# Conditioning in column blocks, with the query products accumulated block by block

### Which function is being tuned?

```python
ada = (c @ w_ada[l] + b_ada[l])[:, None, :]          # 6 x 1024 columns
sh1, sc1, g1, sh2, sc2, g2 = jnp.split(ada, 6, axis=-1)
h = x * (1.0 + sc1) + sh1
proj = h @ w_in[l]
q, k, v, qi, ki, wi, fl = jnp.split(proj, split_at, axis=-1)
# indexer of mixer A: qi is 8 heads of 64, ki 64 wide, wi 8 wide
rel = relu(einsum('bthd,bsd->bths', qi, ki))
score = einsum('bths,bth->bts', rel, wi) * 64 ** -0.5   # causal, then top 128 keys
# mixer D: bias from cumsum(log_sigmoid(fl + b_forget))
# four mixers, gates h @ w_merge_gate, w_out, layer norm, then a 16-expert MoE
```

### What does the change do?

The shift and scale columns are loaded, summed and applied in three blocks, of 512, 256 and 256 columns of each (h chunks 0 to 3, 4 and 5, 6 and 7). The four query chunks are loaded behind the first block, and the other two blocks behind them. The products of w_x and of the four query chunks are taken block by block; each of the five accumulates in a PSUM bank of its own (0 and 4 to 7), so XT_BANKS is shortened. The query weights get high and low tiles of their own (in the room of mask_t, the arena and bc), the masks are loaded last, after the query products, and the first mixer's four chunks are loaded once the low parts of the query weights are made. The high parts of h chunks 4 to 7 are made on ScalarE instead of VectorE. Waits for masks and forget rows move to where they are first used.

```diff
-PJ0 = 6
+PJ0 = 2
...
-XT_BANKS = [0, 1, 2, 4, 5, 6, 7, 1]
+XT_BANKS = [1, 2, 6, 7, 1, 2, 1, 2]
+BLOCKS = ((0, 4), (4, 6), (6, 8))
...
-        ada1_w = part(0, 64).rearrange("p (m k n) -> p m k n", m=2, k=KC)
+        ada1_w = [part(at, 2 * kb).rearrange("p (k m n) -> p k m n", k=KC, m=2)
+                  for at, kb in ((0, 16), (16, 8), (32, 8))]
...
+        qi_hi = [nc.alloc_sbuf_tensor_at(f"qi_hi{i}", [P, KC, P], F32R,
+                                         offset=mask_at + 4096 * i if i < 3 else arena_at + 52 * 1024) for i in range(CH0)]
+        qi_lo = [nc.alloc_sbuf_tensor_at(f"qi_lo{i}", [P, KC, P], F32R, offset=bc_at + 4096 * i) for i in range(CH0)]
...
-            def ada1_load(i):
-                m, k = divmod(2 * i, KC)
-                src = w_ada[:, k:k + 2, m * D:m * D + D]
-                sp.dma_start(ada1_w[:, m, k:k + 2], src).then_inc(ada1_in[i], 16)
-
-            for i in range(5):
-                ada1_load(i)
+            def ada1_load(b, i):
+                first, stop = BLOCKS[b]
+                for m in range(2):
+                    src = w_ada[:, 2 * i:2 * i + 2, m * D + P * first:m * D + P * stop]
+                    sp.dma_start(ada1_w[b][:, 2 * i:2 * i + 2, m], src).then_inc(ada1_in[b][i], 16)
+
+            for i in range(KC // 2):
+                ada1_load(0, i)
             sp.dma_start(tokens[:], x_dram).then_inc(x_in, 16)
-            for i in (5, 6, 7):
-                ada1_load(i)
             sp.wait_ge(w_x_zero, 1)
             for row, off, n in ((0, OFF_KI, DH), (ROW_F, OFF_WI + IH, HPM), (ROW_W, OFF_WI, IH)):
                 sp.dma_start(w_x[:, :, row:row + n], w_in[:, :, off:off + n]).then_inc(qi_in, 16)
             sp.dma_start(b_f, a["b_forget"].rearrange("o h -> h o")).then_inc(qi_in, 16)
 
-            def qi_load(i):
+            for i in range(CH0):
+                sp.wait_ge(ada1_s, i + 1)
                 raw_load(i, w_in[:, :, OFF_QI + P * i:OFF_QI + P * i + P])
-
-            sp.wait_ge(ada1_s, KC // 2)
-            for i in range(CH0):
-                qi_load(i)
-            sp.wait_ge(ada1_s, KC // 2 + 2)
+            sp.wait_ge(ada1_s, KC)
+            for b in (1, 2):
+                for i in range(KC // 2):
+                    ada1_load(b, i)
+            sp.dma_start(rows_dram[0:2], a["alibi"][1:3]).then_inc(rows_out, 16)
+            sp.dma_start(rows_dram[3], a["alibi"][0]).then_inc(rows_out, 16)
+            for j in range(RING):
+                sp.wait_ge(lo_r, j + 1)
+                chunk_load(j, 1)
+            sp.wait_ge(ada1_s, 2 * KC)
             ada_load(2, 0)
             ada_load(2, 1)
-            sp.wait_ge(ada1_s, 2 * KC)
-            sp.dma_start(mask_t[:], a["masks"].rearrange("m p n -> p m n")).then_inc(masks_in, 16)
-            sp.dma_start(rows_dram[0:2], a["alibi"][1:3]).then_inc(rows_out, 16)
-            sp.dma_start(rows_dram[3], a["alibi"][0]).then_inc(rows_out, 16)
+            sp.wait_ge(ada1_s, 3 * KC)
+            sp.wait_ge(rows_out, 32)
+            row_load(0, 0)
+            row_load(0, 1)
             sp.wait_ge(pj_free[0], 1)
             for lo in (0, DH):
                 sp.dma_start(kiT[lo:lo + DH, :], x_t[0:DH, :]).then_inc(ki_in, 16)
-            sp.wait_ge(rows_out, 32)
-            row_load(0, 0)
-            row_load(0, 1)
             sp.wait_ge(fg_step, 7)
             for i in range(ST):
                 sp.dma_start(rows_dram[2, :, OFF[i]:OFF[i + 1]], fgs[:, 2, 0:P * i + P]).then_inc(forget_out, 16)
-
-            for j in range(RING):
-                sp.wait_ge(pj_full, 3 + j)
-                chunk_load(j, 1)
+            sp.wait_ge(qi_full, CH0)
+            sp.dma_start(mask_t[:], a["masks"].rearrange("m p n -> p m n")).then_inc(masks_in, 16)
...
             def turn_x(k):
+                if k >= 4:
+                    pe.wait_ge(h_ready, k - 3 if k < 6 else k - 1)
                 for t in range(ST):
                     mm = pe.transpose(xt[k][:, t * P:t * P + P], tokens[:, t, k * P:k * P + P], eye[:])
                 mm.then_inc(xt_full, 1)
 
+            def ada1_columns(b):
+
+                first, stop = BLOCKS[b]
+                pe.wait_ge(ada1_s, KC * (b + 1))
+                for m in range(2):
+                    for c in range(stop - first):
+                        col = KC * m + first + c
+                        at = P * ((stop - first) * m + c)
+                        mm = pe.matmul(sc_ps[1][:, col:col + 1], ada_sum[b][:, at:at + P], ones[:, 0:1], start=True, stop=True)
+                mm.then_inc(ada1_c, 1)
+
+            def x_product(b):
+
+                for k in range(*BLOCKS[b]):
+                    pe.wait_ge(h_ready, k + 1)
+                    mm = pe.matmul(pj[0][0:ROWS_X, :], w_x[:, k, :], h32[:, k, :], start=(k == 0), stop=(k == KC - 1))
+                return mm
+
+            def qi_product(i, b):
+
+                pe.wait_ge(lo_r, i + 1)
+                for k in range(*BLOCKS[b]):
+                    pe.wait_ge(h_lo_r, k + 1)
+                    ps = banks[4 + i]
+                    pe.matmul(ps[:], qi_hi[i][:, k, :], h_hi[:, k, :], start=(k == 0), stop=False)
+                    pe.matmul(ps[:], qi_hi[i][:, k, :], h_lo[:, k, :], start=False, stop=False)
+                    mm = pe.matmul(ps[:], qi_lo[i][:, k, :], h_hi[:, k, :], start=False, stop=(k == KC - 1))
+                return mm
+
+            ada1_columns(0)
             pe.wait_ge(x_in, 16)
-            for k in range(KC - 1):
+            for k in range(6):
                 turn_x(k)
-            for m in range(2):
-                pe.wait_ge(ada1_s, KC * (m + 1))
-                mm = columns(sc_ps[1], ada_sum[:, m], KC * m)
-            mm.then_inc(ada1_c, 1)
-            pe.wait_ge(h_ready, 2)
-            turn_x(KC - 1)
-
             pe.wait_ge(qi_in, 64)
-            for k in range(KC):
-                pe.wait_ge(h_ready, k + 1)
-                mm = pe.matmul(pj[0][0:ROWS_X, :], w_x[:, k, :], h32[:, k, :], start=(k == 0), stop=(k == KC - 1))
-            mm.then_inc(pj_full, 1)
+            x_product(0)
+            for i in range(CH0):
+                if i == CH0 - 1:
+                    ada1_columns(1)
+                qi_product(i, 0)
+            x_product(1)
+            turn_x(6)
+            turn_x(7)
+            for i in range(CH0):
+                if i == CH0 - 1:
+                    ada1_columns(2)
+                qi_product(i, 1)
+            x_product(2).then_inc(pj_full, 1)
+            qi_product(0, 2).then_inc(qi_full, 1)
+            qi_product(1, 2).then_inc(qi_full, 1)
             pe.wait_ge(pj_free[0], 1)
             for t in range(ST):
                 mm = pe.transpose(pj[1][:, t * NX:t * NX + NX], soft[ROW_F:ROWS_X, 5, t * P:t * P + P],
                                   eye[ROW_F:ROWS_X, ROW_F:ROWS_X])
             mm.then_inc(pj_full, 1)
+            qi_product(2, 2).then_inc(qi_full, 1)
+            qi_product(3, 2).then_inc(qi_full, 1)
...
-            pe.wait_ge(h_lo_r, KC)
-            for i in range(CH0):
-                pe.wait_ge(lo_r, i + 1)
-                split_product(take(2 + i), i).then_inc(pj_full, 1)
-
-            pe.wait_ge(pj_free[0], 3)
-            pe.wait_ge(pj_free[1], 3)
+            pe.wait_ge(qi_out, CH0)
             pe.wait_ge(ki_in, 32)
-            pe.wait_ge(ada1_r, 1)
+            pe.wait_ge(ada1_r, len(BLOCKS))
...
-            act.wait_ge(ada1_r, 1)
-            for k in range(KC):
-                act.wait_ge(xt_full, k + 1)
-                act.activation(h32[:, k, :], banks[XT_BANKS[k]][:], ACT.Identity, bias=ada_c[:, 0, k:k + 1],
-                               scale=ada_c[:, 1, k:k + 1]).then_inc(h_ready, 1)
+            def h_block(b):
+                act.wait_ge(ada1_r, b + 1)
+                for k in range(*BLOCKS[b]):
+                    act.wait_ge(xt_full, k + 1)
+                    act.activation(h32[:, k, :], banks[XT_BANKS[k]][:], ACT.Identity, bias=ada_c[:, 0, k:k + 1],
+                                   scale=ada_c[:, 1, k:k + 1]).then_inc(h_ready, 1)
+                    if b:
+                        act.wait_ge(h_ready, k + 1)
+                        act.activation(h_hi[:, k, :], h32[:, k, :], ACT.Copy).then_inc(h_hi_late, 1)
 
             def high(chunks, j):
 
                 act.wait_ge(raw_in[j % RING], 4 * chunks + 16)
                 act.activation(whi[:, j % RING], raw[:, j % RING], ACT.Copy).then_inc(hi_r, 1)
 
-            high(0, 0)
-            high(0, 1)
+            h_block(0)
+            for i in range(CH0):
+                act.wait_ge(raw_in[i], 16)
+                act.activation(qi_hi[i][:], raw[:, i], ACT.Copy).then_inc(hi_r, 1)
+            h_block(1)
+            h_block(2)
+            high(CH0, 0)
+            high(CH0, 1)
...
-                act.wait_ge(pj_full, 3 + i)
-                act.activation(qiT[:, i, :], pj[i % 2][:], ACT.Copy).then_inc(pj_free[i % 2], 1)
-                high((i + 2) // RING * RING, i + 2)
```

(92 more changed lines are left out.)

### What did one profiled run look like?

The page is one execution under the profiler, slowest core; times in us unless marked ns, Lnnn a source line. Parts: engine busy times, 40 slices in busy tenths (PEclk is TensorE's granted clock), DMA queues, the critical chain, the costliest instruction groups (busy, mean ns, idle before and its releaser), DMA issues.

```text
span 1006.6 us, 11651 instructions
## 1 busy us (share of the span) xinstructions
PE 894.7 (89%) x4015; PEld 649.5 (65%) x4015; DVE 562.0 (56%) x951; ACT 436.3 (43%) x718; POOL 325.1 (32%) x192
## 2 busy tenths in 40 slices
PE   1798999999999999999999996189999999999950
PEld 0574777787778877787776554166676676677620
DVE  4735854558454954412443456646766766666527
ACT  0324344543545254624452111456666666756411
POOL 0241435476446736484545012510000000000066
PEclk9786899999999999999999997589999999999985
DMA  8940246435552656434645716659999999999352
GB/s 349 290 127 22 72 150 232 154 104 165 179 198 83 177 162 218 130 112 151 210 139 199 258 78 216 244 207 327 384 383 385 383 378 387 388 371 375 118 184 108
DMA packets 131880, 221.40 MB, mean 220 GB/s; under 512 B 8608, under 2 KB 70388, under 8 KB 131592
## 3 DMA queue, kind: packets, MB, share of 16 engines
q1 hardware_dynamic: 124792, 195.83, 56.4%
q10 hardware_dynamic: 4752, 16.78, 4.2%
q0 software_dynamic: 2304, 8.39, 2.3%
HBM read 206.01 MB, written 23.15 MB: 228 GB/s over the span
## 4 chain that ended last, share of the span: by engine, by line
PE 67%; issue 10%; POOL 8%; DVE 7%; DMA 3%; ACT 3%; SPq 0%; POOLq 0%; DVEq 0%; ACTq 0%
PE bank L843 11%; PE bank L577 7%; PE bank L579 6%; PE bank L578 6%; PE bank L815 6%; PE bank L817 6%; PE bank L816 6%; PE bank L719 6%; PE bank L597 2%; POOL arena L1512 2%; DMA arena<-in_w_ada 2%; POOL wlo L1489 2%; PE bank L664 2%; PE bank L805 2%; POOL arena L1521 1%
## 5 line engine op out<-in xcount | busy, mean ns | idle before, releaser
L1489 POOL TENSOR_TENSOR wlo<-arena,whi 128x1024 fp32r<-128x1024 f32 x68 | 163.6, 2410 | 268.0 <-ACT whi L893 268.0
L577 PE MATMUL bank<-h_hi,whi 128*128 128x512 f32 x480 | 193.5, 403 | 5.2 <-DVE h_lo L1091 2.1
L579 PE MATMUL bank<-h_hi,wlo 128*128 128x512 f32 x480 | 188.8, 393 | 0.0
L578 PE MATMUL bank<-h_lo,whi 128*128 128x512 f32 x480 | 188.7, 393 | 0.0
L843 PE MATMUL bank<-arena,bc 128*128 128x512 f32 x256 | 114.3, 600 | 0.8 <-DVE bc L1401 0.8
L577 PEld LDWEIGHTS bank<-h_hi,whi 128*128 128x128 f32 x480 | 91.4, 190 | 27.5 <-issue 5.8
L1577 POOL DMA_INDIRECT arena<-y_slots,slot_i x8 | 7.6, 956 | 304.3 <-DMA y_slots<-soft 302.4
L579 PEld LDWEIGHTS bank<-h_hi,wlo 128*128 128x128 f32 x480 | 91.2, 190 | 19.7
L578 PEld LDWEIGHTS bank<-h_lo,whi 128*128 128x128 f32 x480 | 91.5, 191 | 17.7
L817 PE MATMUL bank<-w_lo,hs_hi 128*128 128x512 f32 x256 | 101.2, 395 | 0.0
L1174 DVE CUSTOM_DVE_ANT_0 soft<-bank,arena 128x128 f32<-128x128 f32 (+3 forms) x64 | 28.7, 486 | 121.8 <-issue 121.7
(11 more groups left out here) (187 smaller groups left out, 1497.0 us busy)
## 6 DMA issues: line engine op xcount, KB each, us to landing
arena<-in_w_exp_gate SPq DMA_DIRECT2D x16, 2048.0 KB, 10.7
arena<-in_w_exp_up SPq DMA_DIRECT2D x16, 2048.0 KB, 10.3
arena<-in_w_exp_down SPq DMA_DIRECT2D x16, 2048.0 KB, 10.2
arena<-in_w_ada SPq DMA_DIRECT2D x32, 512.0 KB, 4.8
arena<-in_w_merge_gate SPq DMA_DIRECT2D x32, 512.0 KB, 3.8
arena<-in_w_in SPq DMA_DIRECT2D x28, 512.0 KB, 4.0
arena<-row_bias SPq DMA_DIRECT2D x16, 640.0 KB, 5.3
arena<-in_w_ada SPq DMA_DIRECT2D x8, 1024.0 KB, 12.3
```

What stands on the lines that cost most here:

```text
L577: pe.matmul(ps[:], whi[:, slot, k, :], h_hi[:, k, :], start=(k == 0), stop=False)
L578: pe.matmul(ps[:], whi[:, slot, k, :], h_lo[:, k, :], start=False, stop=False)
L579: mm = pe.matmul(ps[:], wlo[:, slot, k, :], h_hi[:, k, :], start=False, stop=(k == KC - 1))
L1489: pool.tensor_tensor(wlo[:, slot], raw[:, slot], whi[:, slot].bitcast(F32), ALU.subtract).then_inc(lo_r, 1)
```

### What were the times without the change?

| | |
|---|---|
| median of three runs (lowest, highest) | 1008.26 us (1006.06, 1008.35) |
| the profiled execution | 1008.45 us, span 1006.6 us |
| TensorE matmul busy | 894.7 us, 89% |
| VectorE / ScalarE / GpSimd busy | 562.0 / 436.3 / 325.1 us |
| mean granted TensorE clock | 0.938 |
| 0 to 30 us: TensorE busy, DMA share | 7.43 us, 0.92 |
| 30 to 53 us: TensorE busy, clock | 14.97 us, 0.67 |
| 53 to 82 us: TensorE busy, clock | 26.09 us, 0.91 |
| 82 to 102 us: TensorE busy, clock | 19.91 us, 0.51 |

### What did the forecast say?

Serial stages ahead of the first mixer product bound the kernel; query products from 28 us, ending near 61 to 62, forget gates near 65, 27 us of scores, mixer near 92, 13 us earlier: 995 us, range 990 to 1002.

### Faster or slower?

New time over old: 0.9959, so close to no change.

The changed kernel takes 1003.16 us (median of seven runs, 1001.78 to 1003.80) against 1007.40 us before (1005.79 to 1008.35) in the same runs. The ratio is 0.9959, 95% interval 0.9947 to 0.9971: faster by 4.2 us, where 13 were forecast, and 1.2 us above the upper bound of the range.

A forecast was written before the change was run, and what follows sets the result against it.

The forecast's parts named there:

- The stages ahead of the first mixer product: Up to 105.3 us: all conditioning columns land, then modulation and low parts of h, query products and scores, one after another.
- The query products were pulled forward: Before the scores: the first query product can start near 28 us instead of 52.6, once half as much must land first.
- The forget-gate chain does take over: VectorE's forget-gate chain, which had much slack, ends near 65 us, and VectorE begins the scores only then.
- Two terms of the sum: Ahead of the scores: 1 to 2 us of waits for h blocks, and 10.3 us from w_x product to forget-gate chain's end.
- the second half of w_ada: Loads during the query products: it lands by 40 us, which TensorE's work hides.
- the rest of the sum: From 28 us: 24.8 query products, 5 w_x products, 3 column products and late transposes; end near 61 to 62; mixer near 92.
- GpSimd's 2.8 us per low part: Ahead of the query products: low parts on GpSimd cost 2.8 us each.
- The masks were forecast to land near 72 us: At the scores: masks, issued behind the forget-gate chain, land near 72 us, just when the first eight score rows need them.
- The way to the slower side: Query products: low clock, 96 matmuls at 0.43 us, 41 us; w_x products stall, masks late: 1012 us; slower 0.04.

### Why the prediction had the direction right and the size wrong

**The main cause of the outcome.** The change starts the query products at 30.1 us instead of 52.6, because only half of the shift and scale columns has to land first, and the products end 11.8 us earlier (65.7 against 77.45). Only 5.05 us of that reach the first mixer product, because on the new path VectorE is held up beside GpSimd twice. With GpSimd's work taken out of both places the kernel took 991.76 us instead of 1003.16, so this cost 11.4 us, more than the whole shortfall of 8.2 us against the 995 us that were forecast. That kernel leaves work out; a complete one, with the forget-gate chain behind the scores, took 996.46 us.

**What was right.** The stages ahead of the first mixer product bound the kernel there. The query products were pulled forward nearly as far as forecast at their start (near 28 forecast, 30.1 measured; the first four chunks of h were there at 26.6, not at 22). The shift passes whole to the end: in all six profiled executions the part behind the first mixer product takes 900.2 to 901.7 us. The forget-gate chain does take over, as forecast, though by another link: the forecast had VectorE begin the scores late, and in the trace TensorE's first score product waits for ScalarE's copies of the query products, which stand in program order behind ScalarE's part of the gates.

**The step that failed: what VectorE's work costs beside GpSimd.** Two terms of the sum were too small for this reason. The prediction had TensorE's work hide the second half of w_ada, with 1 to 2 us of waits for the blocks of h in all, so that the w_x product would end near 55; TensorE waited 4.19 us at one place, and the product ended at 59.6. And it gave 10.3 us from the end of the w_x product to the end of the forget-gate chain, the distance it had before; it became 14.9 (59.6 to 74.5). Before the change that distance held 3.2 us in which VectorE was still at the low parts of h, and then 7.20 us of the chain's own, with GpSimd idle. The chain's own part was 12.96 us after it. In the changed kernel the sums and the chain both run beside GpSimd:

- The sums of block 1, the shift and scale columns for h chunks 4 and 5. GpSimd makes four low parts in 10.56 us from 27.6 on, and the two sums of VectorE that fall beside the last two of them take 2.70 us instead of 0.76. The sums ended 4.25 us later than in the kernel where GpSimd's four operations were cut to one column in 128 (TensorE's column products at 43.03 against 38.78). TensorE idled 4.19 us, and its clock, 1.00 from 30 to 39 us, was granted at 0.84 from 39 to 50 (at 0.69 in two other kernels' executions with gaps of 4.41 and 4.44 us, at 1.00 in the two with gaps of 0.91 and 0.82). So TensorE's work did not hide the second half, although within the sums no transfer was late. With the low parts cut the w_x product ended at 54.5 us, as forecast, and the kernel took 998.19 us, 4.97 less.
- The forget-gate chain. Two low parts for the mixer (4.95 us from 60.12) and the clearing of mixedT (3.50 us from 65.02) lie on its first three operations: 7.33 us instead of 1.57, or 5.76 lost, the whole of the chain's growth. With GpSimd kept quiet there the kernel took 998.41 us, 4.75 less. With the chain moved behind the scores and the masks loaded ahead of it, and all work done, it took 996.46 us.

With both places undisturbed the w_x product ended at 54.6 us and the query products at 60.6 (61 to 62 forecast; the terms given for it add up to 61.8 to 62.8), and the mixer began at 89.79 us, where 92 was forecast. So the rest of the sum held. It came out a little too cautious because the first score product did not wait for the end of VectorE's chain, as the forecast had it: there it began at 63.06 us, and that chain ended at 64.0.

Something smaller was overlooked: VectorE's chain begins at 61.51, though the w_x product had ended at 59.6. ScalarE's copy of that product stands behind two high parts of the mixer's weights (1.90 us from 59.09). No run moved them, so what this costs is not shown.

The Trainium skill, page "SBUF — State Buffer", section "Who interferes with whom", states the rule behind this: VectorE and GpSimd share a pair of ports; a VectorE instruction with two SBUF inputs contends with a GpSimd instruction that reads SBUF, but not with one that only writes; one in a 2-port mode contends with GpSimd as well, whoever issues first has the shared pair for its whole instruction, and the other blocks. The traces agree: the two-input sum took 2.70 us beside the low parts, of which four took 10.56 us, and a VectorE clearing beside the mixer's low parts kept its 1.34 us in the kernel with the forget chain last. The one-input operation on 4 partitions took 3.26 us beside a clearing of 3.50 us that only writes; by the rule it ran in a 2-port mode, which no row shows.

**The signs were in the trace of before.** The low parts of h were one row of its chain, 9.12 us for eight operations. The group of that line in the kernel before (shortest, median and longest in ns, first and last start in us):

```profile
L1091 DVE TENSOR_TENSOR h_lo<-mixedT,h_hi x8: 677/681/2835, 43.4 to 51.9; 128x512 fp32r<-128x512 f32 x8
```

The median is 0.68 us, the longest 2.84, and GpSimd's first two low parts ran beside them from 44.0 to 49.6 us. Eight times 0.68 is 5.4; by the runs above, the other 3.7 us are VectorE held up beside GpSimd. The prediction used GpSimd's 2.8 us per low part as a rate and never asked what VectorE did in that time. The rate itself was one beside VectorE: with VectorE idle a low part took 2.39 us. A second sign stood at the start of the scores, on the chain of waits (start us, us, kernel before):

```profile
79.07 2.34 POOL L1489 TENSOR_TENSOR wlo<-arena,whi 128x1024 fp32r<-128x1024 f32 x1 [3.04 <-ACT whi L893]
...
79.40 2.16 DVE L1123 TENSOR_SCALAR arena<-soft,wi_t 128x256 f32<-128x256 f32 x1 [19.61 <-ACT soft L914]
```

The same operation takes 0.35 us in the changed kernel, where GpSimd is idle at that point.

**A smaller miss.** The masks were forecast to land near 72 us, just when needed. They are issued behind the forget rows, whose chain ended at 74.5, so they landed at 83.5 and VectorE waited 2.14 us. The kernel with the masks loaded ahead did not wait, and there it took 25.91 us from the first score product to the mixer instead of 26.74, so by this comparison the wait cost about 0.8 us. It was not tried by itself.

The way to the slower side, in which TensorE stays at its low clock through the query products at 0.43 us each, did not occur: from 30 to 39 us they ran at 0.23 us each; there the low clock came only after the gap of 4.19 us.

### What carries over to other kernels?

When a change moves work onto a path, price each operation by what will run beside it in the new order, not by its duration in the old one, and ask of every VectorE operation that reads SBUF what GpSimd does at that time. Contention does not show as idle time but as long durations: compare the longest with the median of a group before taking its sum as a cost. And after shortening a path, list what had slack beside it (here small gate operations and a mask load, nearly 20 us of slack before), since that can become the path.

### What did the runs show of the hardware that was not expected?

How long VectorE was held up did not depend on the size of its own operation, but on when the GpSimd operation beside it ended: the two sums and the three gate operations each ended 0.3 to 0.6 us after it. So an operation on 4 partitions of 512 columns went from 0.41 to 3.26 us. The price of TensorE's gap was more than the gap: after 4.2 us idle, matmuls of 512 columns started 0.43 us apart for some 3.5 us (43.97 to 47.45) against 0.23 before and after. How much clock was granted from 39 to 50 us varied between executions of kernels with nearly the same gap (0.84, 0.69, 0.69). From the second column products to the transposes of block 2, the same work, it took 7.06, 8.57 and 8.65 us in these three, and 6.19 in the two kernels whose gap was 0.91 and 0.82 us.
